# From u quad 38 on, expert products go to PSUM and normed rows are read from SBUF

## The edit

The copies into `held` are gone, and products read `hidden[t]` from SBUF for all slots. From slot 152 (u quad 38) products are written to the same two PSUM banks (`aside`), where nothing reads them; each such product waits until the one before it has signalled its end. `hidden[1]` and `hidden[2]` become ring buffers only when their tile's products are done (u quads 64 and 96), so the rings have 7 and not 8 u buffers from quad 44 to 80, and 14 and not 16 v buffers from v quad 78 to 98; the order in which buffers join changes.

```diff
-HELD_FROM = {t: max(t * TILE_Q, 38) for t in range(1, TILES)}
+ASIDE_FROM = 38
...
-U_AT, U_FILL, U_OLD = ring(TILES * SLOTS + DEC, {0: 4, 44 * QUAD: 8, 80 * QUAD: UR})
-V_AT, V_FILL, V_OLD = ring(TILES * SLOTS + DEC, {0: 8, 56 * QUAD: 12, 78 * QUAD: VR})
+U_AT, U_FILL, U_OLD = ring(TILES * SLOTS + DEC, {0: 4, 44 * QUAD: 7, 80 * QUAD: UR})
+V_AT, V_FILL, V_OLD = ring(TILES * SLOTS + DEC, {0: 8, 56 * QUAD: 12, 78 * QUAD: 14, 98 * QUAD: VR})
...
-        U += [hidden[0], resid[0], hidden[1], O]
+        U += [hidden[0], resid[0], O, hidden[1]]
...
-        V += [hidden[2], resid[1], GT[:, SAMPLE, 0:D], GT[:, SAMPLE, D:2 * D]]
+        V += [GT[:, SAMPLE, 0:D], GT[:, SAMPLE, D:2 * D], hidden[2], resid[1]]
...
-        held = pair[:, :]
+        aside = pair[:, :]
...
+                elif U_AT[s] == 7:
+                    pool.wait_ge(S["u_used"], 2 * SLOTS)
                 elif U_AT[s] == 6:
-                    pool.wait_ge(S["held"], 1)
-                elif U_AT[s] == 7:
                     emptied(pool, "post", TILES - 1, 0)
...
-                elif V_AT[s] == 12 and V_OLD[s] is None:
-                    pool.wait_ge(S["held"], 2)
-                elif V_AT[s] == 13 and V_OLD[s] is None:
+                elif V_AT[s] == 14 and V_OLD[s] is None:
+                    pool.wait_ge(S["u_used"], 3 * SLOTS)
+                elif V_AT[s] == 15 and V_OLD[s] is None:
                     pool.wait_ge(y_out[1], 16)
-                elif V_AT[s] >= 14 and V_OLD[s] is None:
+                elif V_AT[s] in (12, 13) and V_OLD[s] is None:
...
-            def hold(t):
-
-                for i in range(2):
-                    emptied_scores = nth(TILES - 1, NH - 2 + i) + 1
-                    dve.wait_ge(free[i], emptied_scores)
-                dve.wait_ge(S["u_used"], HELD_FROM[t] * QUAD)
-                V_.tensor_copy(held, hidden[t]).then_inc(S["held"], 1)
-                dve.wait_ge(S["held"], t)
+            def product(s, u):
+
+                if s < ASIDE_FROM * QUAD:
+                    return u
+                if s > ASIDE_FROM * QUAD:
+                    dve.wait_ge(S["u_used"], s)
+                return aside
 
             def quad(q):
-                if q in HELD_FROM.values():
-                    hold(q // TILE_Q)
+                if q == ASIDE_FROM:
+                    for i in range(2):
+                        dve.wait_ge(free[i], nth(TILES - 1, NH - 2 + i) + 1)
...
-                        row = held if q >= HELD_FROM[1] else hidden[q // TILE_Q]
-                        V_.scalar_tensor_tensor(u, u, 1.0, row, ALU.mult, ALU.mult,
+                        V_.scalar_tensor_tensor(product(s, u), u, 1.0, hidden[p // SLOTS], ALU.mult, ALU.mult,
                                                 accum_out=dots[:, p // TOPK % 4, p % TOPK:p % TOPK + 1]).then_inc(S["u_used"], 1)
...
-                        V_.scalar_tensor_tensor(u, u, 1.0, hbc[b % HBC], ALU.mult, ALU.mult,
+                        V_.scalar_tensor_tensor(product(s, u), u, 1.0, hbc[b % HBC], ALU.mult, ALU.mult,
```

More of the change, by code:

```diff
@@ L430, in hybrid_step_kernel @@
                   "id_in", "es_in", "es_out", "es_in_s", "es_out_s", "sg", "swm", "tT", "kd", "eps", "g_out", "ga_in", "gb_in",
-                  "eV", "vi", "wS", "sel", "copies_b", "held"):
+                  "eV", "vi", "wS", "sel", "copies_b"):
             sem(n)
```

## The computation

```python
def expert_block(args):
    xb, eb, gb = args
    u = jnp.take(u_tab, eb, axis=0)
    act = jax.nn.gelu(jnp.einsum('cd,ced->ce', xb, u, preferred_element_type=jnp.float32),
                      approximate=False)
    v = jnp.take(v_tab, eb, axis=0)
    out = jnp.einsum('ce,ced->cd', (gb * act).astype(v.dtype), v, preferred_element_type=jnp.float32)
    return out.astype(xb.dtype)
```

## The kernel as it stood

| | before |
|---|---|
| median of 3 runs | 1912.13 us (1911.61 to 1916.02) |
| profiled execution | 1902.97 us, its span 1900.9 us |
| PE, DVE, ACT, POOL busy | 74%, 64%, 20%, 56% |
| moved by DMA | 706.36 MB, mean 372 GB/s |
| share of the gathers' queue | 83.4% of 16 engines |

### Profiler output for the unedited kernel

The page is one execution under the profiler, slowest core; times in us unless marked ns, Lnnn a source line. Parts: engine busy times, 40 slices in busy tenths (PEclk is TensorE's granted clock), DMA queues, the critical chain, the costliest instruction groups (busy, mean ns, idle before and its releaser), DMA issues.

```text
span 1900.9 us, 17856 instructions
## 1 busy us (share of the span) xinstructions
PE 1405.0 (74%) x4958; PEld 610.7 (32%) x4958; DVE 1213.6 (64%) x3335; ACT 371.6 (20%) x927; POOL 1059.4 (56%) x1082
## 2 busy tenths in 40 slices
PE   8999998975986787666997766766556565566578
PEld 5444444542543344322332332322111111111122
DVE  1015353378576777676766667778987878998452
ACT  2112542221222222111111111121111112111011
POOL 3010000047565767676557776667777777677672
PEclk9999998977997899787999887887777677778768
DMA  9999997779899989999999999999999999999995
GB/s 327 364 325 361 356 355 259 245 256 389 313 404 393 380 318 391 360 402 403 381 378 358 397 403 403 405 405 410 409 409 409 409 409 409 410 409 409 409 410 220
DMA packets 226116, 706.36 MB, mean 372 GB/s; under 512 B 21137, under 2 KB 46641, under 8 KB 225993
## 3 DMA queue, kind: packets, MB, share of 16 engines
q0 software_dynamic: 166912, 612.40, 83.4%
q1 hardware_dynamic: 59104, 92.82, 14.1%
HBM read 700.65 MB, written 72.61 MB: 407 GB/s over the span
## 4 chain that ended last, share of the span: by engine, by line
DMA 39%; PE 22%; issue 14%; DVE 12%; POOL 10%; ACT 1%; SPq 1%; DVEq 0%; POOLq 0%; ACTq 0%
DMA arena<-in_peer_u_dram,e_all 13%; DMA GT<-in_peer_u_dram,e_all 9%; DMA XS<-in_peer_u_dram,e_all 7%; PE bank L985 5%; POOL WR L680 4%; DMA PP<-in_peer_u_dram,e_all 4%; PE bank L1097 3%; PE bank L1114 3%; PE bank L1213 2%; PE bank L1192 2%; POOL XS L680 2%; POOL arena L680 2%; DVE XS L1511 2%; DMA WR<-in_peer_v_dram,arena 2%; POOL GT L680 2%
## 5 line engine op out<-in xcount | busy, mean ns | idle before, releaser
L1097 PE MATMUL bank<-WR,arena 128*64 128x512 f32 x1600 | 500.9, 746 | 204.1 <-DMA WR<-in_peer_v_dram,arena 178.4
L680 POOL DMA_INDIRECT WR<-in_peer_v_dram,arena x400 | 388.6, 972 | 185.0 <-issue 124.1
L680 POOL DMA_INDIRECT XS<-in_peer_u_dram,e_all x231 | 241.9, 1047 | 215.8 <-DVE XS L1511 77.8
L1097 PEld LDWEIGHTS bank<-WR,arena 128*64 128x64 f32 x1600 | 144.9, 170 | 532.3 <-issue 473.1
L1511 DVE SCALAR_TENSOR_TENSOR XS<-XS,bank 128x1024 f32<-128x1024 f32 x117 | 141.4, 1220 | 79.0 <-DMA XS<-in_peer_u_dram,e_all 76.7
L1511 DVE SCALAR_TENSOR_TENSOR XS<-XS,GT 128x1024 f32<-128x1024 f32 x114 | 138.3, 1226 | 81.9 <-DMA XS<-in_peer_u_dram,e_all 80.8
L1511 DVE SCALAR_TENSOR_TENSOR GT<-GT,bank 128x1024 f32<-128x1024 f32 x105 | 126.8, 1220 | 70.8 <-DMA GT<-in_peer_u_dram,e_all 68.7
L1097 PE MATMUL bank<-arena 128*64 128x512 f32 x240 | 112.2, 890 | 77.5 <-DMA arena<-in_peer_v_dram,arena 71.4
L680 POOL DMA_INDIRECT arena<-in_peer_u_dram,e_all x144 | 143.3, 995 | 46.4 <-issue 41.7
L1511 DVE SCALAR_TENSOR_TENSOR arena<-arena,bank 128x1024 f32<-128x1024 f32 x106 | 129.1, 1221 | 9.4 <-DMA arena<-in_peer_u_dram,e_all 5.8
L680 POOL DMA_INDIRECT GT<-in_peer_u_dram,e_all x105 | 101.6, 967 | 43.0 <-issue 30.7
(11 more groups left out here) (240 smaller groups left out, 2112.1 us busy)
## 6 DMA issues: line engine op xcount, KB each, us to landing
out_dram<-in_cache_a_k_dram POOLq DMA_DIRECT2D x8, 4064.0 KB, 54.3
out_dram<-in_cache_a_v_dram POOLq DMA_DIRECT2D x8, 4064.0 KB, 54.4
GT<-in_w_peer_q_dram SPq DMA_DIRECT2D x17, 1024.0 KB, 16.2
WR<-in_w_in_dram SPq DMA_DIRECT2D x8, 2048.0 KB, 25.9
WR<-in_w_out_dram SPq DMA_DIRECT2D x6, 2048.0 KB, 19.6
WR<-in_peer_v_dram,arena POOLq DMA_INDIRECT x400, 12.3
WR<-in_w_branch_a_dram SPq DMA_DIRECT2D x6, 1024.0 KB, 10.8
WR<-in_w_branch_b_dram SPq DMA_DIRECT2D x6, 1024.0 KB, 13.9
```

The lines of the kernel that those rows point to most:

```text
L680: nc.gpsimd.indirect_dma_start(dst, None, table, bass.IndirectOffsetOnAxis(ap=idx, axis=0))\
L1097: last = nc.tensor.matmul(b[c][R * j:R * j + R, :], diag[D_AT[p // QUAD]][:, s % 4, :], V[V_AT[s]][:, c * CHUNK:(c + 1) * CHUNK], start=Fa ...
```

## Forecast, written ahead of the run

The prediction took gathers of expert rows, with DMA engines busy throughout, to pace the kernel from u quad 38 (about 860 us) to the end. It summed 1912 + 0 + 2 = 1914 us, range 1904 to 1931.

## Measured

Change in run time: +2.0%.

| | before | after |
|---|---|---|
| median | 1910.12 us (10 runs) | 1949.88 us (9 runs) |
| ratio | | 1.0203, 95% interval 1.0178 to 1.0228 |
| span of the profiled execution | 1900.9 us | 1944.1 us |
| POOL (GpSimd) busy | 1059.4 us | 1167.8 us |

What follows compares the result with a forecast made beforehand.

Steps and rivals of the forecast that it cites:

- its sum: Whole kernel: 1912 + 0 + 2 = 1914 us, the 2 us being for one u buffer fewer.
- Paced by the gathers, the DMA engines busy throughout, a queue of 24 us: From u quad 38 (about 860 us) to the end: gathers set the pace, landing 24.2 us after issue, some 19 in flight.
- none of what the change does lies on the path while transfers stay queued: From u quad 38 on: copies removed, product writes moved and waits added cost the end 0 us while transfers stay queued.
- The slower case of the prediction: All 760 later gathers: 0.968 us and not 0.937 each, up to 24 us, end at 1936 us; slower had chance 0.33.
- The 2 us that the sum allowed for one u buffer fewer: Quads 44 to 80: queue about 2.5 us shallower, harmful where the DMA falls short (900 to 1000 us); 2 us more.
- The wait of each product for the one ahead: Products written to PSUM: bounded by the accumulator read, 0.083 us each, at most 31 us of VectorE, off the path.
- The product in PSUM: 368 product writes moved from SBUF to PSUM, each taken to last 1.221 us as before.
- A gain would need transfers that run faster without VectorE's writes to SBUF: DMA plateau: it showed no sign of such faster transfers; faster by over 0.3% had chance 0.20.

## Review

### Why the prediction was wrong

The main cause of the measured outcome: from u quad 38 on each product reads both operands from SBUF, and a gather that GpSimd starts under such a product is held until the product ends. With everything else of the change in place and one operand read from PSUM, the kernel took 1905.6 us against 1905.1 (ratio 1.0008, 0.9987 to 1.0030); with the change as it is, 1949.9 against 1910.1 (1.0203). The forecast was 1914 us, with a range of 1904 to 1931; it gave this hold nothing in its sum, and 24 us at most as a rival.

How much is held up was counted in the traces, over all gathers that start from 860 to 1880 us. After the change 348 of 711 start under a product and take 1.214 us in the mean; 322 of them are held and end 0.80 to 0.81 us after the product; what exceeds 0.937 us adds up to 96 us. In the kernel before 329 of 748 start under a product (one operand in PSUM) and take 0.938 us; the excess is 0.7 us. With both operands in SBUF and products written over the u rows it was 80 us with the wait and 82 without it; there the kernel took 1925 and 1933 us. In the kernel with everything but the second SBUF operand it was 1.5 us.

The Trainium skill, page "SBUF — State Buffer", section "Who interferes with whom", says that a VectorE instruction with two SBUF inputs contends with a GpSimd instruction that reads SBUF, that the lock on the shared ports is exclusive, and that the order of issue decides who blocks. This trace agrees: the held gathers end 0.80 us after the product, and with one input in PSUM the excess is 0.7 us and not 96. A gather takes its row numbers from SBUF; that it is the read of these which waits is argued from that page and was not tried.

How it reaches the end of the kernel: the kernel before issued 386 gathers in the 500 us from 1300 on, one in 1.295 us, and kept the DMA full at 409 GB/s; after the change it issued 353, one in 1.416 us, and the DMA took 374 GB/s. Gather for gather, the one that before was issued at 1324 us came 18 us later, the one at 1791 us 59 us later, and the last was issued at 1928.6 us and not at 1880.0, 48.6 us later. The work behind it ended 15.5 us and not 20.9 us after it: 48.6 less 5.4 is the 43.2 us by which the span grew.

From the gather at about 858 us to the last, the gathers themselves took 97.5 us more (817.1 and not 719.6), and GpSimd stood idle between them for 50.4 us less (253.5 and not 303.9). So about half of the holding cost nothing. GpSimd used to wait in that time: from 860 to 1900 us for VectorE, TensorE and one store, 81.5 us in the kernel before and 18.4 after.

Point by point:

- "Paced by the gathers, the DMA engines busy throughout, a queue of 24 us": right for the kernel before. The step that failed was the next one, that none of what the change does lies on the path while transfers stay queued. GpSimd needs 1.24 us for a gather that nothing holds (0.94 and 0.30 of issue), and the DMA, by the estimate of 524 KB at 409 GB/s, 1.28: a feeder that is 3% faster does not keep a queue full when its pace goes from 1.295 to 1.416 us, 9% more. After the change a gather landed 6.4 us after its issue.
- The slower case of the prediction named the mechanism, gathers that take longer when products read both operands from SBUF, but left it out of the sum and mis-sized it: 0.031 us on each, from the medians 0.968 and 0.937 of u gathers before and after quad 38 in the kernel before, for 24 us at most. From 1300 to 1800 us the mean of all gathers went from 0.960 us (370.58 us of 386) to 1.112 (392.39 of 353), 0.152 us. The durations have two humps, free gathers at 0.94 us and held ones from 1.0 to 1.97, and a median says little of it. The kernel before had shown it: the u gathers with the median of 0.968 us have a maximum of 1.991, and the gathers from 560 to 860 us, while products still read both operands from SBUF, took 201.47 us for 193, 1.044 us in the mean. By that mean the estimate for 760 gathers is 81 us of holding and not 24.
- The 2 us that the sum allowed for one u buffer fewer: the kernel before with the new rings alone measured 1.0013 (0.9994 to 1.0032), no difference.
- The wait of each product for the one ahead, taken as at most 31 us of VectorE off the path: it alone moves nothing, as the kernel with wait, PSUM write and one PSUM operand shows (1.0008). With both operands in SBUF and products in SBUF, 1.0115 (1.0070 to 1.0159) with the wait and 1.0160 (1.0107 to 1.0213) without it cannot be told apart.
- The product in PSUM, taken at the 1.221 us of before: it took 1.233, and its accumulator read 0.142 us and not 0.083. Off the path this would be nothing. In step with the gathers it makes the step 1.40 us and not 1.34; the two kernels that differ in the write alone measured 1.0203 (1.0178 to 1.0228) and 1.0115 (1.0070 to 1.0159). That the step is the reason is read from the traces and was not tried by itself.
- "A gain would need transfers that run faster without VectorE's writes to SBUF": no run shows one. With products in PSUM and one operand there, the plateau stayed at 409 GB/s.

### What to carry to other kernels

Where GpSimd issues indirect gathers back to back, keep one operand of VectorE's long two-operand instructions in PSUM; what the copy into PSUM costs is seen at once, what it spares GpSimd only in the gathers' durations. Before calling an engine off the path, compare its time for one piece with the pace of the stage. Here 1.24 and 1.28 us were so close that a small loss made the other engine the slower one, and the queue only put off the moment: from 1200 to 1300 us, with a median of 12.1 us to landing, the DMA still took 406 GB/s, and from 1600 to 1700 us 366. Where single instructions can be held up, read the group's mean and maximum, not its median.

### What the runs showed of the hardware

The hold is not one of the new products alone. The comparisons of `eq`, two SBUF operands of 864 elements, do the same to a gather in the kernel before; VectorE and GpSimd in order of time there:

```profile
1601.27 1.06 DVE L1470 TENSOR_TENSOR eq<-iota,bposf 128x864 f32<-128x864 f32 x1
1601.51 1.62 POOL L680 DMA_INDIRECT arena<-in_peer_u_dram,e_all  x1 [0.30 <-issue]
```

The gather ends 0.80 us after the comparison (1603.13 and 1602.33). Such holds came to 9 to 15 us from 860 to 1880 us in each of the six kernels, 12.4 in the kernel before.

The hold is short in the other direction. In the kernel with two SBUF operands and no wait, a product that started at 1617.68 us, 0.04 us ahead of a gather, took 1.29 us and not 1.22, while the gather took the free 0.94. The Trainium skill, page "SBUF — State Buffer", section "SBUF: two separate sides", has the shared ports held for a whole instruction; here a gather kept a product back for about 0.07 us of its 0.94, and the measurement decides.

Which of the two is held turns on about 0.04 us. In the six traces, 40 gathers started up to 0.038 us after a product with two SBUF operands: each took 0.94 us. The 102 that started 0.042 to 0.13 us after one all took 1.90 us or more.

The accumulator read that follows a product took 0.142 us where the product went to PSUM and 0.083 us where it went to SBUF, whichever operand came from PSUM.
